# Moving four modulation slices of the second layer from the gate projections to the state sums

**Trace summary.** How to read it: one execution, slowest core, us unless ns; L and a number is a source line. 1 busy time by engine, 2 the same in 40 slices (tenths; PEclk the granted TensorE clock), 3 DMA queues, 4 the chain that set the end, 5 groups by cost and what they waited for, 6 DMA issues and landing times.

```text
span 2081.0 us, 22466 instructions
## 1 busy us (share of the span) xinstructions
PE 1742.5 (84%) x8889; PEld 855.2 (41%) x8889; DVE 508.4 (24%) x939; ACT 382.2 (18%) x626; POOL 127.7 (6%) x209
## 2 busy tenths in 40 slices
PE   5998897999995987787888399979968988888883
PEld 3445666544453433233333145658833322232221
DVE  2223765301234110000100324862140000000002
ACT  3322336400010000000000245362010000000001
POOL 0000000100001000000000100001000000000000
PEclk9999998999997999999999699999988999899897
DMA  9756474312217999999999711324377999999993
GB/s 355 231 203 223 164 261 129 122 41 94 107 56 281 381 408 411 407 416 415 413 414 409 258 47 61 122 61 163 120 302 285 395 421 415 417 418 417 417 420 130
DMA packets 115521, 562.44 MB, mean 270 GB/s; under 512 B 14520, under 2 KB 16744, under 8 KB 82688
## 3 DMA queue, kind: packets, MB, share of 16 engines
q1 hardware_dynamic: 93120, 516.86, 62.8%
q0 software_dynamic: 11744, 31.00, 5.0%
q10 hardware_dynamic: 10592, 13.65, 1.8%
HBM read 546.72 MB, written 21.04 MB: 273 GB/s over the span
## 4 chain that ended last, share of the span: by engine, by line
PE 59%; DMA 28%; DVE 6%; ACT 3%; issue 2%; SPq 1%; DVEq 0%; POOLq 0%; ACTq 0%; POOL 0%
PE ps L627 56%; DMA ring<-in_w_up 25%; DMA ring<-in_w_ada 1%; PE ps L833 1%; PE ps L965 1%; DMA scr<-expert_outputs,scr 1%; SPq L586 0%; DMA scr<-moe_inputs,scr 0%; PE ps L996 0%; SPq L567 0%; DVE scr L1819 0%; DVE scr L1845 0%; DVE scr L1846 0%; ACT scr L1244 0%; DMA expert_outputs<-scr 0%
## 5 line engine op out<-in xcount | busy, mean ns | idle before, releaser
L627 PE MATMUL ps<-ring,scr 128*32 128x512 f32 (+2 forms) x2176 | 571.1, 643 | 108.9 <-DMA ring<-in_w_up 104.9
L627 PE MATMUL ps<-scr 128*128 128x128 f32 (+8 forms) x2184 | 383.1, 457 | 91.0 <-DVE scr L1819 42.5
L627 PEld LDWEIGHTS ps<-ring,scr 128*32 128x32 f32 (+2 forms) x2176 | 181.5, 139 | 490.5 <-issue 440.2
L627 PE MATMUL ps<-xT,ring 128*128 128x512 f32 (+1 forms) x896 | 327.0, 522 | 8.0 <-ACT scr L1133 4.6
L627 PEld LDWEIGHTS ps<-scr 128*64 128x64 f32 (+3 forms) x2184 | 183.2, 154 | 236.2 <-issue 199.4
L1815 DVE TENSOR_TENSOR scr<-scr,ps 128x256 f32<-128x256 f32 x64 | 27.0, 421 | 858.3 <-ACT scr L1312 858.3
L627 PEld LDWEIGHTS ps<-xT,ring 128*128 128x128 f32 x896 | 171.9, 193 | 155.4 <-issue 142.0
L627 PE MATMUL ps<-ring,xT 128*128 128x512 f32 (+1 forms) x448 | 171.5, 539 | 6.4 <-issue 6.4
L1312 ACT ACTIVATE scr<-ps 128x256 f32<-128x256 f32 x64 | 24.5, 383 | 606.9 <-PE ps L627 606.9
L627 PEld LDWEIGHTS ps<-ring,xT 128*128 128x128 f32 x448 | 84.4, 192 | 84.1 <-issue 81.2
L1316 ACT COPY scr<-ps 128x512 f32<-128x512 f32 x64 | 37.5, 585 | 358.1 <-PE ps L627 358.1
(11 more groups left out here) (254 smaller groups left out, 1040.3 us busy)
## 6 DMA issues: line engine op xcount, KB each, us to landing
scr<-in_w_down SPq DMA_DIRECT2D x62, 2048.0 KB, 22.8
ring<-in_w_gate SPq DMA_DIRECT2D x62, 2048.0 KB, 17.4
ring<-in_w_up SPq DMA_DIRECT2D x62, 2048.0 KB, 22.4
ring<-in_w_ada SPq DMA_DIRECT2D x24, 2048.0 KB, 11.9
ring<-in_w_in SPq DMA_DIRECT2D x20, 2048.0 KB, 8.3
scr<-mod_rows POOLq DMA_DIRECT2D x16, 512.0 KB, 6.0
ring<-in_w_out SPq DMA_DIRECT2D x4, 2048.0 KB, 10.6
expert_outputs<-scr ACTq DMA_DIRECT2D x64, 128.0 KB, 8.0
```

What stands on the lines that cost most here:

```text
L627: return pe.matmul(o, a, b, start=first, stop=last)
```

**Timings so far.**

- median of three runs: 2084.2 us (2082.0 to 2087.09)
- the profiled execution, its own time: 2083.04 us
- its span in the trace: 2081.0 us
- TensorE busy: 1742.5 us, 84% of the span
- VectorE, ScalarE busy: 508.4 us, 382.2 us
- chain that ended last: TensorE 59%, DMA 28%, VectorE 6%, ScalarE 3%
- DMA, mean over the span: 270 GB/s
- DMA in the expert stages (most slices of 52 us): 407 to 421 GB/s, often 417
- granted TensorE clock, 300 to 340 us: 1.00
- granted TensorE clock, 340 to 360 us: 0.66

**Task.**

```python
c_act, cc_act = jax.nn.silu(c), jax.nn.silu(c_ctx)
for l in range(DEPTH):
    mod_lat = (c_act @ w_ada[l] + b_ada[l])[:, None, :]     # 1024 -> 6 * 1024
    mod_ctx = cc_act @ w_ada[l] + b_ada[l]
    h, hc = trunk_layer(h, hc, mod_lat, mod_ctx, ...)

# trunk_layer
xl = rmsnorm(h, norm1_g) * (1.0 + sc1) + sh1
pl = split_in(xl @ w_in)          # q, forget gates, values, gz, attention q/k/v, merge gates
a_l, a_c = hgrn2_mixer(...)       # gated linear recurrence: chunk scores, state sums, head norm, silu(gz)
b_l, b_c = gqa_mixer(...)         # attention
# merge by sigmoid gates, output projection, residual, then a two-level mixture of experts
```

**Patch.** The slices 8 to 11 are taken out of the schedule of the gate projections and computed behind the state sums of updates 0 to 3. They get PSUM bank 3 instead of bank 7, and a buffer of their own (`modM`) in place of `modN`. ScalarE copies them behind its six copies of turned keys; TensorE waits for that copy before the mixes of the latent tiles, one of which uses bank 3. GpSimd's queue loads the head gain before it stores the third, and the load queue waits for the stores before it overwrites `modM` with expert weights.

```diff
         modR = area(96, 102).rearrange("p (n c) -> p n c", n=12)
+        modM = area(70, 72).rearrange("p (n c) -> p n c", n=4)
         modN = area(102, 104).rearrange("p (n c) -> p n c", n=4)
...
-        MOD_BANKS = [[5, 0, 1], [7, 7, 7]]
+        MOD_BANKS = [[5, 0, 1], [7, 7, 3]]
...
             for i, t in enumerate(tiles_of(L)):
                 sched.append(("unit", "gz", t))
-                if L == 0:
-                    sched.append(("fill", 8 + i))
...
                     if name == "z9_0":
+                        if L == 0:
+                            sp.wait_ge(*mod_stored.at(1, 128))
                         sp.wait_ge(*mix_turned.at(L, len(tiles_of(L))))
...
-                        if n == 8:
-                            pe.wait_ge(*mod_rows_ready.at(1, 2))
                         modulate(1, (n,))
...
                 if L == 0:
-                    pe.wait_ge(*mod_rows_ready.at(1, 3))
+                    pe.wait_ge(*mod_rows_ready.at(1, 2))
                 turn_keys(0)
                 for u, (d, t) in enumerate(UPDATES):
...
                     ins.then_inc(state_summed.sem, 1)
+                    if L == 0 and u < 4:
+                        modulate(1, (8 + u,))
...
+                if L == 0:
+                    pe.wait_ge(*mod_rows_ready.at(1, 3))
                 for t in range(LAT0, NT):
                     mix(t)
...
-                def copy_next_rows(third):
+                def copy_next_rows(third, rows_):
                     act.wait_ge(*modulation_slice_done.at(1, 4 * third + 4))
-                    if third == 2:
-                        act.wait_ge(*mod_stored.at(1, 64))
-                    act.copy(modN.rearrange("p n c -> p (n c)"), ps[:, 7, :]).then_inc(mod_rows_ready.sem, 1)
+                    act.copy(rows_.rearrange("p n c -> p (n c)"), ps[:, MOD_BANKS[1][third], :]).then_inc(mod_rows_ready.sem, 1)
...
                 for t in tiles:
                     unit("gz", t)
-                if L == 0:
-                    copy_next_rows(2)
...
                     act.copy(kdn[:, u % 2, :], ps[:, 4 + u % 2, :]).then_inc(keys_copied.sem, 1)
+                if L == 0:
+                    copy_next_rows(2, modM)
...
                     store_modulation(1, slice(4, 8), modN, 2)
-                    store_modulation(1, slice(8, 12), modN, 3)
-                    pool.wait_ge(*mod_stored.at(1, 128))
+                    pool.wait_ge(*mod_stored.at(1, 64))
                     pool.dma_start(ng, row(hgrn_norm_g[L])).then_inc(head_gain_in.sem, 16)
+                    store_modulation(1, slice(8, 12), modM, 3)
```

More of the change, by code:

```diff
@@ L1192, in _ @@
                             copy_columns(1, 7)
-                def copy_next_rows(third):
+                def copy_next_rows(third, rows_):
                     act.wait_ge(*modulation_slice_done.at(1, 4 * third + 4))
-                    if third == 2:
-                        act.wait_ge(*mod_stored.at(1, 64))
-                    act.copy(modN.rearrange("p n c -> p (n c)"), ps[:, 7, :]).then_inc(mod_rows_ready.sem, 1)
+                    act.copy(rows_.rearrange("p n c -> p (n c)"), ps[:, MOD_BANKS[1][third], :]).then_inc(mod_rows_ready.sem, 1)
                 if L == 0:
-                    copy_next_rows(1)
+                    copy_next_rows(1, modN)
                 act.wait_ge(*level_scored.at(L, 1 + LEVELS))
```

**Effect.** Run time stayed within half a per cent, up by 0.35%.

The changed kernel takes 2092.5 us (median of 15 runs, 2086.54 to 2098.55); the kernel before took 2086.16 us beside it (15 runs, 2082.0 to 2088.86). The ratio is 1.0035, 95% interval 1.0027 to 1.0043: slower by 7.3 us, between 5.6 and 9.0 us (the two medians alone lie 6.3 us apart). The profiled execution of the changed kernel has a span of 2088.8 us at a granted clock of 0.927; before, the span was 2081.0 us at 0.928.

The account below looks back on a forecast made before the run. The prediction took TensorE to set the pace, with late weight loads deciding the loss: 2084.2 + 4.6 = 2088.8 us, stated as 2089.0 because idle stretches might cost clock; range 2084.0 to 2094.5 us.

Parts of the forecast that it names:

- The gate projections close up and the state sums begin 8.4 us sooner: Gate projections: without four slices of 2.12 us each, 8.5 us in all, state sums begin at about 308.2 instead of 316.6.
- The slices cost the same again between the state sums, since TensorE has no idle time there: State sums: the chain runs through TensorE alone, so the slices cost their 8.5 us again and the move gains nothing.
- Until now a gate projection lay between the freeing of a buffer and its next use: Weight buffers of slices 8 to 11: formerly a gate projection lay in between, now a slice and two updates.
- The load for slice 10 lands 7.8 us after its issue, and TensorE idles for 3.1 us: State sums: slice 8 ends at about 312.6, slice 10's load lands at 320.5; TensorE, ready at 317.4, idles 3.1 us.
- The load for slice 11 lands 5.0 us after the other, since its bytes follow at 417 GB/s, and TensorE idles for 1.7 us: State sums: issued at 316.1, slice 11's 2 MB land at 325.6; TensorE, ready at 323.9, idles 1.7 us.
- the sum of 4.6 us: Last turning of keys: starts at about 327.7 instead of 323.11, a delay of 4.6 us added to the kernel's time.
- The delay lasts to the end: After the last turning: state mixes and head gates follow in order on TensorE, so the 4.6 us should last.
- the strongest way to the other side: Later stages absorb the delay, for instance expert weights streaming at their own pace; 2084 us; chance within 0.2% 0.39.
- New idle stretches may cost clock: TensorE's new idle stretches may also cost some clock, so 2089.0 us was forecast rather than 2088.8.
- its comparison of the last turnings: State sums: last turning of keys at about 327.7 in the changed kernel against 323.11 before, giving 4.6 us.

**Why the prediction was right in direction and cause, and 2.5 us short in size.**

The main cause of the slower time is that TensorE stands still twice, 2.89 and 3.10 us, for the weights of slices 10 and 11, whose loads can only be issued when slices 8 and 9 have freed the two buffers. Together this is 6.0 us; the stretch in question grew by 6.06 us, from 48.66 to 54.72 us, and the whole kernel by a ratio of 1.0035 (5.6 to 9.0 us). With slices 10 and 11 computed from weights already there, everything else as in the changed kernel, the ratio to the kernel before was 0.9994 (0.9984 to 1.0004). With the same late loads, but slices 10 and 11 computed behind the two state mixes, it was 0.9998 (0.9989 to 1.0008). Both leave the four slices in the stage of the state sums, so the place costs nothing that can be measured here, and the wait everything.

The steps of the prediction, one by one:

- *The gate projections close up and the state sums begin 8.4 us sooner.* They did, and by a bit more (its terms give 8.5 us): from the first projection to the first turning of keys it was 37.87 us before (278.73 to 316.60) and 28.45 us after (276.37 to 304.82), 9.4 us less. ScalarE's copies, at 290.14 us, held up no projection.
- *The slices cost the same again between the state sums, since TensorE has no idle time there.* Right. A slice lengthened the step of 1.33 us to 3.66 us, so it cost 2.33 us rather than the 2.12 us that I had taken. Between the projections it had cost as much: one projection is listed with 7.13 us, but its end overlaps the start of the next, and the block of four shows 6.87 us from one to the next ((27.73 - 7.13) / 3), so a slice had taken 9.25 - 6.87 = 2.38 us. Both sides of the sum were too small by the same misreading and cancel: without the waits the stretch took 48.60 us against 48.66.
- *Until now a gate projection lay between the freeing of a buffer and its next use.* This reading was too short. Slice 8 ended at 288.05 us and slice 10 began at 304.30, with two projections and slice 9 between, 16.3 us. It changed nothing in the sum, since these loads were hidden before in any case.
- *The load for slice 10 lands 7.8 us after its issue, and TensorE idles for 3.1 us.* Measured: 7.9 us and 2.89 us. The Trainium skill, page "DMA: Bandwidth & Descriptors", section "Anatomy of one DMA — SWDGE (gpsimd) path", fits a transfer that GpSimd issues by about 2.0 us and its bytes at 436 GB/s. Taken over to these loads of 2 MB, which SyncE issues, that is an estimate of 6.8 us; the trace has 7.8 to 7.9, and the trace decides.
- *The load for slice 11 lands 5.0 us after the other, since its bytes follow at 417 GB/s, and TensorE idles for 1.7 us.* This step failed in size. It landed 6.8 us after the other (317.56 to 324.40) and the wait was 3.10 us. The extra 1.4 us are the part of the stretch's loss that the sum of 4.6 us lacked. That another load took its share of the rate was refuted: with the next load issued later, and with none issued behind it at all, the landings were 6.75 and 6.89 us apart. Fifteen of the load's sixteen shares came nearly as forecast, 5.4 us after the landing of slice 10's weights (at 322.89 us); the sixteenth came 1.47 us later, at 324.36, and only then is the semaphore full. A 16 KB packet of instructions had started at 321.24 us, while the load was under way. In the kernel with nothing issued behind the load, the last twelve packets of weights start as such a packet ends, at 326.14 us, when the other 15 shares are through. So bytes over a rate gave the landing of fifteen shares, and a fetch of instructions ahead of the sixteenth set the wait. The same page of the Trainium skill, section "Why a DMA increments its semaphore by 16 and not by 1", says that the engines of a transfer finish independently and that only the full count means that all has landed. The trace agrees: 15 increments by 322.89 us, the last at 324.36.
- *The delay lasts to the end.* Right: behind by 3.92 us (6.28 us more than at the entry) at the end of the attention, 3.92 us at the start of the mixture of experts. No later stage absorbed it, which the prediction had named as the strongest way to the other side.
- *New idle stretches may cost clock.* They didn't: the granted clock read 1.00 in every microsecond of the idle stretches, and the attention behind took 0.2 us longer.

The predicted 2089.0 us was 4.8 us above the 2084.2 us known then: 4.6 us of delay and 0.2 us for the clock. (The two idle times it names, 3.1 and 1.7 us, add up to 4.8 us; its comparison of the last turnings gave 4.6.) The measured change is 7.3 us; 6.06 us are traced to the stretch, 0.2 us to the attention, and the rest lies within the interval. In the two profiled executions another 3.9 us arise behind the start of the experts, most of it between GpSimd's load of the second gate in the first layer and its load of the first gate in the second: 280.4 us before, 283.5 us after. But with only slices 10 and 11 moved it took 285.0 us and with these two computed behind the mixes 284.7 us, and neither kernel is slower than the one before; the two kernels that reordered the loads behind and kept both waits took 281.0 and 281.3 us. So that part doesn't go with the change.

**What to carry to other kernels.**

Before moving work that consumes a streamed buffer, look at when its refill can be issued: bringing two consumers of one buffer closer than issue to landing (here 5.1 us from slice 8's end to slice 10's turn, against 7.9 us for the load; 8.1 us from slice 9's end to slice 11's turn, against 11.1 us; before the change 16.3 us) turns a hidden load into idle time of the engine that sets the pace. Moving work between two stretches that are both full on that engine gained nothing here even without the waits (48.60 us against 48.66), so only the loss was left. If the work has to go there, put independent work between the freeing of the buffer and its next use: the later state sums and a mix ahead of slice 10, and another mix ahead of slice 11, took the loss from 7 us to none that can be measured (ratio 0.9998). Leave some margin: there the last slice started 0.04 us after its weights had landed.

**What the runs showed of the hardware that I hadn't expected.**

Two full loads of 2 MB, the second issued 3.7 us behind the first, landed 7.8 to 7.9 and 11.0 to 11.1 us after their issue, 6.75 to 6.9 us apart, though the DMA engines moved 380 to 420 GB/s and 2 MB pass in about 5.4 us at 390 GB/s. The rest is one share in sixteen: the last increment of the semaphore came 1.4 to 1.8 us behind the fifteenth in all four kernels, each time with a 16 KB packet of instructions (1.11 us on a DMA engine) started during the load. So a fetch of instructions can hold up the landing of a whole load, and through it TensorE.

A slice's narrow matmuls cost the same in both places, 2.38 us between large projections and 2.33 us between small dependent products. The 2.12 us that the durations in the timeline seem to give are too small, since the end of a group of matmuls overlaps the start of the next.
